# Thirteen modulation chunks of the first layer's MLP, summed on VectorE

## The diff under test

A new kind of chunk, `SideOnDve`, is computed for one condition vector, that of the second block. VectorE multiplies the eight 128x512 rows of SIDE by the vector's eight columns and sums them in MODROW: rows 0 to 2 behind tile 0 of the hosting unit, rows 3 to 7 behind tile 1. Ahead of tile 2 it transposes MODROW in 32x32 blocks into VAR and sums the blocks into SIDESUM (128x16). TensorE gathers as before, 4 columns rather than 12. The chunks are handed out anew: the last down unit ahead of layer 0's loop hosts chunk 0 of matrix 2 in the new kind, the loop's twelve units the twelve chunks of matrix 3 in the new kind, and matrix 1, which needs both of the first block's vectors, goes to other hosts in the old kind. Each unit hosts as many chunks as before.

```diff
+        flip_at = 3
         ...
+            if K.s("side_summed"):                      # Side.sp, ahead of the load of SIDE
+                e.wait_ge(sem["side_summed"], K.at("side_summed"))
...
+    class SideOnDve(Side):
+        V = 2
+        PARTS = {0: range(0, 3), 1: range(3, KT)}
+        flip_at = 2
+
+        def pe_rows(self, e, K, j):
+            pass
+
+        def sums(self, e, K, m):
+            for k in self.PARTS.get(m, ()):
+                v = CC[:, k, self.V:self.V + 1]
+                if k == 0:
+                    e.wait_ge(sem["side_loaded"], K.at("side_loaded", 16))
+                    e.tensor_scalar(MODROW[:, :], SIDE[:, k, :], v, None, ALU.mult).then_inc(K.up("dve_done"), 1)
+                    continue
+                e.wait_ge(sem["dve_done"], K.own("dve_done"))
+                last = k == KT - 1
+                e.scalar_tensor_tensor(out=MODROW[:, :], in0=SIDE[:, k, :], scalar=v, in1=MODROW[:, :], op0=ALU.mult,
+                                       op1=ALU.add).then_inc(K.up("side_summed" if last else "dve_done"), 1)
+
+        def flip(self, e, K, j):
+            e.wait_ge(sem["side_summed"], K.own("side_summed"))
+            e.transpose(VAR[:, :], MODROW[:, :]).then_inc(K.up("dve_done"), 1)
+            e.wait_ge(sem["dve_done"], K.own("dve_done"))
+            e.tensor_reduce(SIDESUM[:, :], VAR[:, :].rearrange("p (b i) -> p b i", i=32), AX.X, ALU.add) \
+                .then_inc(K.up("side_flipped"), 1)
+
+        def pe_turn(self, e, K, j):
+            ...
+            for a in range(4):
+                ins = e.matmul(PS[5][32 * a:32 * a + 32, 0:4], CON[:, C_SEL:C_SEL + 32], blocks[:, :, a],
+                               start=True, stop=True)
+            ...
         # Unit.dve, in the loop over m
-                if self.side and m == 3 and not (self.by_k or self.hold):
+                if self.side and m == self.side.flip_at and not (self.by_k or self.hold):
                     self.side.flip(e, K, 0)
                 e.wait_ge(sem["products"], K.at("products", m + 1))
                 self.read_dve(e, K, m)
                 ...
                     self.nxt.split_dve(e, K, m)
+                if self.side:
+                    self.side.sums(e, K, m)
...
     SIDES = {
-        0: [(0, c) for c in range(4, 12)] + [(2, c) for c in range(4)],
-        1: [(2, c) for c in range(9, 12)] + [(3, c) for c in range(9)],
+        0: [(0, c) for c in range(4, 12)] + [(1, c) for c in range(4)],
+        1: [(1, c) for c in range(8, 12)] + [(2, c) for c in range(1, 9)],
     }
...
-        hosted = [(2, c) for c in range(4, 9)] if l == 0 else [(3, 9), (3, 10), (3, 11)]
-        hosted = [Side(*c) for c in hosted] + [None] * (5 - len(hosted))
+        hosted = [(1, c) for c in range(4, 8)] if l == 0 else [(2, 9), (2, 10), (2, 11)]
+        hosted = [Side(*c) for c in hosted] + ([SideOnDve(2, 0)] if l == 0 else [None] * 2)
...
-        body = [up_gated(l, tok, 256 * u, 2 * u, 1024, Side(1, u, 6) if l == 0 else None) for u in range(4)]
-        body += [down(0, 8, half, 8, Side(1, 4 + half, 6) if l == 0 else None, True) for half in range(2)]
+        body = [up_gated(l, tok, 256 * u, 2 * u, 1024, SideOnDve(3, u, 6) if l == 0 else None) for u in range(4)]
+        body += [down(0, 8, half, 8, SideOnDve(3, 4 + half, 6) if l == 0 else None, True) for half in range(2)]
```

More of the change, by code:

```diff
@@ L169 @@
             "tap_done", "tile_squared"],
-    "dve": ["weight_low", "dve_read", "side_flipped", "side_added", "dve_done", "centred", "input_low", "one_minus_a2", "scanned",
+    "dve": ["weight_low", "dve_read", "side_summed", "side_flipped", "side_added", "dve_done", "centred", "input_low", "one_minus_a2", "scanned",
             "max_done", "probs_ready", "branch_low", "keys_copied", "hidden_low", "var_done",
@@ L214, in build @@
     SM = sb("SM", [P, 16])
+    SIDESUM = sb("SIDESUM", [P, 16])
     REG = offset[0]
@@ L375, in dve, with sums @@
                 .then_inc(K.up("side_added"), 1)
+    class SideOnDve(Side):
[3 more added lines that the diff above has]
+        def pe_rows(self, e, K, j):
+            pass
+        def sums(self, e, K, m):
+            for k in self.PARTS.get(m, ()):
[15 more added lines that the diff above has]
+        def pe_turn(self, e, K, j):
+            reader, count = K.bank[5]
+            e.wait_ge(sem[reader], K.value(reader, count))
+            e.wait_ge(sem["side_flipped"], K.at("side_flipped", j + 1))
+            blocks = SIDESUM[:, :].rearrange("p (q a) -> p q a", a=4)
+            for a in range(4):
+                ins = e.matmul(PS[5][32 * a:32 * a + 32, 0:4], CON[:, C_SEL:C_SEL + 32], blocks[:, :, a],
+                               start=True, stop=True)
+            ins.then_inc(K.up("side_turned"), 1)
+            K.bank[5] = ("side_added", K.s("side_added") + j + 1)
+        def dve(self, e, K, j):
+            e.wait_ge(sem["side_turned"], K.at("side_turned", j + 1))
+            c = self.at(K)
+            name, first = bmod[self.mat]
+            t, r = place[name]
+            dyn = K.turn is not None and self.per_turn
+            dst = MODT[:, self.mat, bass.ds(4 * c, 4), self.V] if dyn else MODT[:, self.mat, 4 * c:4 * c + 4, self.V]
+            bias = VEC[:, t, bass.ds(4 * c + (r + first), 4)] if dyn else VEC[:, t, r + first + 4 * c:r + first + 4 * c + 4]
+            e.tensor_tensor(dst, PS[5][:, 0:4], bias, ALU.add).then_inc(K.up("side_added"), 1)
```

## The program it belongs to

```python
# first block, layer l (w_mod[l]: 1024 x 6144); two condition vectors
sh1, sc1, g1, sh2, sc2, g2 = split(silu(c)     @ w_mod[l] + b_mod[l], 6)
csh1, csc1, ...            = split(silu(c_ctx) @ w_mod[l] + b_mod[l], 6)
...
x_lat = layer_norm(ALPHA * x_lat + (1 + g1) * mixer(...), ...)
f_lat = (silu(h @ w_gate) * (h @ w_up)) @ w_down      # h = x_lat * (1 + sc2) + sh2
x_lat = layer_norm(ALPHA * x_lat + (1 + g2) * f_lat, ...)   # the same for x_ctx in layer 0
# second block, layer i; one condition vector
sh_m, sc_m, gt_m, sh_f, sc_f, gt_f = split(silu(c_2) @ w_mod_2[i] + b_mod_2[i], 6)
```

## Where the time went without the edit

| | before |
|---|---|
| median of 3 runs | 2249.67 us (2245.5 to 2253.77) |
| profiled execution, its span | 2250.97 us, 2249.2 us |
| TensorE products busy | 2021.5 us (90%) |
| TensorE weight loads busy | 1630.8 us (73%) |
| VectorE busy | 1221.5 us (54%) |
| ScalarE busy | 842.7 us (37%) |
| GpSimd busy | 139.3 us (6%) |
| products of `Side` chunks (line 352) | 704 records, 86.4 us busy |
| loads of SIDE | 2048 KB each, 8.2 us to landing (median) |

### Its profile

One profiled execution on the slowest core, in us unless ns is written; L12 is line 12 of the kernel. 1 busy time (PEld: TensorE's weight loads), 2 busy tenths in 40 slices (PEclk: granted clock), 3 DMA queues, 4 the chain that ended last, 5 costly groups with the idle time before them and its releaser, 6 DMA issues. The chain is left out here.

```text
span 2249.2 us, 31789 instructions
## 1 busy us (share of the span) xinstructions
PE 2021.5 (90%) x12460; PEld 1630.8 (73%) x12460; DVE 1221.5 (54%) x2045; ACT 842.7 (37%) x1357; POOL 139.3 (6%) x121
## 2 busy tenths in 40 slices
PE   3999889799989999999798888989997789987997
PEld 1677557436757777777586573879996789986997
DVE  5423353464555434334632666566667866676665
ACT  2422252244233122222531533353445644444443
POOL 0000000000030001203000000020111300000000
PEclk8999899899989999999899999999998999998998
DMA  7425214203453644554464250776552436642663
GB/s 247 149 94 184 75 56 130 63 1 112 151 187 103 205 160 160 196 168 149 162 208 145 68 181 1 242 237 215 188 186 87 156 117 203 187 150 94 193 190 104
DMA packets 280757, 332.05 MB, mean 148 GB/s; under 512 B 13190, under 2 KB 229692, under 8 KB 280508
## 3 DMA queue, kind: packets, MB, share of 16 engines
q1 hardware_dynamic: 268608, 323.05, 44.0%
q10 hardware_dynamic: 12028, 7.32, 1.3%
HBM read 329.31 MB, written 1.05 MB: 147 GB/s over the span
## 5 line engine op out<-in xcount | busy, mean ns | idle before, releaser
L437 DVE TENSOR_TENSOR SL<-RAW,SH 128x1024 fp32r<-128x1024 f32 (+2 forms) x448 | 525.2, 1176 | 482.8 <-ACT SH L431 477.1
L473 PE MATMUL ps<-AH,SH 128*128 128x256 f32 (+1 forms) x1984 | 652.9, 329 | 57.7 <-DVE AL L950 39.4
L474 PE MATMUL ps<-AL,SH 128*128 128x256 f32 (+1 forms) x1984 | 645.7, 325 | 0.0
L475 PE MATMUL ps<-AH,SL 128*128 128x256 f32 (+1 forms) x1984 | 644.6, 325 | 0.0
L431 ACT ACTIVATE SH<-RAW 128x1024 fp32r<-128x1024 f32 (+2 forms) x448 | 443.4, 997 | 457.3 <-PE ps L475 309.4
L473 PEld LDWEIGHTS ps<-AH,SH 128*128 128x128 f32 x1984 | 384.5, 194 | 119.3 <-issue 65.8
L475 PEld LDWEIGHTS ps<-AH,SL 128*128 128x128 f32 x1984 | 384.3, 194 | 29.2
L474 PEld LDWEIGHTS ps<-AL,SH 128*128 128x128 f32 x1984 | 384.6, 194 | 27.4
L473 PE MATMUL ps<-HH,SH 128*128 128x256 f32 (+1 forms) x992 | 305.3, 308 | 2.7 <-DVE HL L691 1.6
L474 PE MATMUL ps<-HL,SH 128*128 128x256 f32 (+1 forms) x992 | 302.7, 305 | 0.0
L475 PE MATMUL ps<-HH,SL 128*128 128x256 f32 (+1 forms) x992 | 302.6, 305 | 0.0
(11 more groups left out here) (251 smaller groups left out, 2080.9 us busy)
## 6 DMA issues: line engine op xcount, KB each, us to landing
SIDE<-in_w_mod SPq DMA_DIRECT2D x45, 2048.0 KB, 8.2
RAW<-in_ffn_w SPq DMA_DIRECT2D x64, 1024.0 KB, 5.4
RAW<-in_w_in SPq DMA_DIRECT2D x44, 1024.0 KB, 5.7
RAW<-in_w_ffn_gate SPq DMA_DIRECT2D x22, 1024.0 KB, 10.2
RAW<-in_w_ffn_up SPq DMA_DIRECT2D x22, 1024.0 KB, 5.4
RAW<-in_w_ffn_down SPq DMA_DIRECT2D x16, 1024.0 KB, 5.4
RAW<-in_w_branch SPq DMA_DIRECT2D x24, 512.0 KB, 4.1
RAW<-in_w_out SPq DMA_DIRECT2D x8, 1024.0 KB, 5.4
```

The source lines that it names most:

```text
L437: e.tensor_tensor(SL[:, m, 0:kt, :], RAW[p][:, 0:kt, o:o + P], SH[:, m, 0:kt, :].bitcast(F32), ALU.subtract).then_inc(K.up("weight_low"), 1)
L473: e.matmul(ps, SH[:, m, k, :], xh, start=k == 0, stop=False)
L474: e.matmul(ps, SH[:, m, k, :], xl, start=False, stop=False)
L475: ins = e.matmul(ps, SL[:, m, k, :], xh, start=False, stop=k == self.kt - 1)
```

## Forecast, written ahead of the run

The prediction took TensorE as the bound and removed thirteen stops of 1.95 us, 25.4 us in all, with VectorE's added 6 us per unit costing TensorE no wait: 2224 us, 8 times in 10 between 2215 and 2236.

## On the chip

Run time stayed within half a per cent, down by 0.28%.

| | before | after |
|---|---|---|
| median of 20 runs each | 2251.64 us (2245.5 to 2263.29) | 2245.05 us (2238.17 to 2253.28) |
| ratio, 95% interval | | 0.9972 [0.9961, 0.9984] |
| profiled execution, its span | 2250.97 us, 2249.2 us | 2249.2 us, 2247.4 us |
| TensorE products busy | 2021.5 us | 2008.9 us |
| VectorE busy | 1221.5 us | 1310.9 us |

The change made the kernel faster by 0.28%: 0.0028 x 2251.64 = 6.3 us, where 25 us were forecast.

What follows compares the result with a forecast made beforehand.

Steps and rivals of the forecast that it cites:

- the sum: Whole kernel: thirteen stops of TensorE's products removed, 13 x 1.95 = 25.4 us, with no wait for VectorE counted.
- What TensorE gives up: In each chunk, the stop of TensorE's product stream ahead of the last tile: 1.95 us, thirteen of them removed.
- TensorE should not wait: At the hosting units: the split weights are needed a unit later, so VectorE's added work costs TensorE no time.
- The estimate: VectorE's added work, 6 us per unit; in the tightest down unit, sums and flip end near 898.6 us, last tile 901.96.
- The named way to the other side: First layer's MLP stretch: the closed stream lowers TensorE's granted clock from 1.00 to 0.9, adding 33 us, about 2257 us.

## Afterwards

### Why the prediction missed

The forecast was 2224 us, 8 times in 10 between 2215 and 2236; measured were 2245.05 us, a ratio of 0.9972 [0.9961, 0.9984]. The direction was right, the size a quarter. The main cause: two costs that the sum held at nothing took back most of 25 us. VectorE's sums came late in the down units (some 13 us), and a new buffer of 64 bytes a partition moved the operands HH and HL to an address at which TensorE's 256-column products of them follow each other more slowly (about 9 us).

**What TensorE gives up: right, and sized a little low.** The sum took 1.95 us for each stop of the product stream, 25.4 us for thirteen, all on the path. In the traces an up unit of the loop, from its first product to that of the next unit, went from 24.28 us (804.36 to 828.64) to 22.16 us (795.57 to 817.73 after), 2.12 us each. Behind a stop the next two products also start 0.34 us apart (871.33 and 871.67 us before) and not 0.23, which the sum left out. From the first product of the first chunk's unit to the last product of layer 0 were 312.4 us before and 285.0 us with only two passes of VectorE in the down units, so the thirteen gave 27.4 us. With HH and HL at their old address and only two of VectorE's eight passes in each chunk of the down units, the kernel took 2226.09 us, a ratio of 0.9888 [0.9859, 0.9918], or 25.2 us less than before (18.5 to 31.7).

**"TensorE should not wait": wrong, about 13 us.** The estimate put the end of the sums, and of the transpose and reduction behind them, in the tightest down unit some 3 us ahead of the unit's last tile. In the trace after, the reduction ended about 1.7 us after the unit's last product had begun, and TensorE stood idle for 1.37 us. Three things were left out of that estimate. The unit itself gets some 2 us shorter when the stop goes, so the deadline moves forward with the gain. A pass took 0.75 us, not 0.69. And in the loop's down units GpSimd sums the statistics at the same time: of the five passes in one such unit, two took 1.78 and 1.66 us beside GpSimd's work and the other three 0.75 us. The listing of that one line after (its records' shortest, median and longest duration in ns) spans just that:

```profile
L405 DVE SCALAR_TENSOR_TENSOR MODROW<-SIDE,CC,MODROW x91: 743/752/1787, 763.9 to 1044.1; 128x512 f32<-128x512 f32 x91
```

The Trainium skill says it in "SBUF — State Buffer", section "Who interferes with whom": a VectorE instruction with two SBUF inputs contends with a GpSimd instruction that reads SBUF. The trace agrees: such a pass took 0.75 us beside an idle GpSimd and up to 1.79 us beside a busy one. Of the 91 records of this line, ten took 1.66 to 1.79 us, each beside an addition of GpSimd, and the other 81 took 0.75 us. That contention was read from the trace and not taken away in a run of its own. One of the five down units waited without it: it has six rows of weights per tile instead of eight, and from its first product to its last were 16.2 us, in the next down unit 21.7.

The lateness was paid twice: 7.7 us in four gaps at the ends of down units, and 5.1 us ahead of the normalisation that ends layer 0, where a tile that VectorE reads late delays the statistics (19.04 us became 24.10 us between the last product of the layer and the first of the next). With the buffers at their old address, leaving out six of the eight passes in every chunk made the kernel 14.7 us faster (2237.8 to 2223.14 us); leaving them out in the five down units alone gave the same ratio, 0.9888.

**What the sum did not have at all: the address, about 9 us.** The prediction read the new code and not the new declaration. Padding the kernel before with the same 64 bytes, and nothing else, made it slower by 0.41% [0.26, 0.57], 9.2 us: the 256-column products of HH and HL then start 120 ns apart, not 114. Of the 2976 products in the trace that read them, 2256 are of this kind, so 2256 x 6.1 ns = 13.8 us lost, against 720 x 5.9 ns = 4.2 us won on the 512-column ones of layer 0: 9.6 us. The loss fell into the 1157 us behind the change, where the same 7796 products of TensorE took 1179 us. The products of HH and HL took 14.2 us more there. A granted clock of 0.94 instead of 0.95 in that stretch stands beside the rest of these 22 us; that part was not separated.

**The sum again**: with the 25.4 us of the forecast, 25.4 - 12.8 - 9.2 = 3.4 us; with the 27.4 us that the traces show, 5.4 us. Measured were 6.3 us [3.6, 8.8]. The address term alone has an interval from 5.9 to 12.8 us, and a cost of the clock was not separated: its mean over whole runs was 0.952 in the changed kernel, and 0.952 with the buffers put back, beside 0.956 of the kernel before. The agreement is no finer than that.

**The named way to the other side: not what happened.** A clock falling to 0.9 throughout the stretch was to add 33 us. From 761 us to the last product of layer 0 the granted clock was 1.00 after the change, as before. It fell only in the pause behind that product, to 0.73 (0.74 before). The kernel with the same dense stream in the up units and no late down unit kept the full 25 us.

### What to carry to other kernels

When work leaves the bounding engine, the deadline of the engine that takes it over comes forward by the same amount; check it in the unit where that engine shares its time with a third one, and price a pass by rows from that unit. Follow a late result to the next point where everything is joined (here a normalisation), for there it is paid again. And give a new small buffer a place behind the others: if a stretch with unchanged instructions changes its time, compare the mean duration of the same instruction by operand, and put the old addresses back alone before explaining anything else.

### What the runs showed of the hardware

The pace of TensorE's products depended on where in SBUF the moving operand begins. HH and HL (float32 rounded for TensorE, one weight load per product) at the address of the kernel before had product records of 276 ns at 256 columns; 128 bytes further 280 ns; 64 bytes further 283 ns, the value that AH has in all of these kernels. Start to start, the 256-column products were on average 114, 118 and 120 ns apart (before, 128 and 64 bytes further), and the 512-column ones 233, 229 and 227 ns: the address that is faster for one width is slower for the other. Over the whole kernel 64 bytes cost 0.41% [0.26, 0.57] and 128 bytes 0.27% [0.09, 0.45]. What in the address decides it was not found.

GpSimd slowed in its turn: one of its 128x512 additions took 2.20 us beside a weight split and the first pass on VectorE, the next one 1.55 us beside the second pass, and another 1.28 us where VectorE did neither. The ends of these records fit turns: the first addition ended 1.15 us after the split, the first pass 0.55 us after that addition, the next addition 1.15 us after that pass, and the second pass 0.55 us after that addition.
